# Group 1's rows and first mixing keys ahead of group 0's GLA pass, later gate weights, and scales spread as rounded halves

**Trace summary.** One profiled execution on the slowest core, in us unless ns is written; L12 is line 12 of the kernel. 1 busy time (PEld: TensorE's weight loads), 2 busy tenths in 40 slices (PEclk: granted clock), 3 DMA queues, 4 the chain that ended last, 5 costly groups with the idle time before them and its releaser, 6 DMA issues.

```text
span 725.0 us, 12204 instructions; the slowest of 8 cores (722.0 to 725.0 us)
## 1 busy us (share of the span) xinstructions
PE 707.7 (98%) x4790; PEld 643.8 (89%) x4790; DVE 545.4 (75%) x917; ACT 435.8 (60%) x825; POOL 149.0 (21%) x206
## 2 busy tenths in 40 slices
PE   6998999999999999999999999999999999999996
PEld 6997989999999998998978988998889999889984
DVE  2987898989898988985578886767666756666554
ACT  4776856565656566365654865757557755665542
POOL 8205134243335335804600010100000000000000
PEclk9999999999999999999999999999999999999999
DMA  8810215131512105453333356464464766666641
GB/s 196 166 25 35 60 60 60 59 60 60 60 60 60 60 1 174 117 175 117 129 105 117 118 158 204 147 218 128 148 171 140 227 197 184 186 194 175 209 135 58
DMA packets 47929, 89.77 MB, mean 124 GB/s; under 512 B 3392, under 2 KB 10736, under 8 KB 47744
## 3 DMA queue, kind: packets, MB, share of 16 engines
q1 hardware_dynamic: 46896, 87.21, 42.2%
q0 software_dynamic: 832, 1.78, 1.0%
q10 hardware_dynamic: 144, 0.00, 0.0%
HBM read 87.93 MB, written 1.05 MB: 123 GB/s over the span
## 4 chain that ended last, share of the span: by engine, by line
PE 92%; DMA 3%; DVE 2%; ACT 1%; issue 1%; SPq 0%; DVEq 0%; ACTq 0%
PE pair L1807 28%; PE pair L1809 28%; PE pair L1808 28%; DMA raw<-in_w_in 2%; DMA xr<-in_xrows 1%; DVE kc L1282 1%; PE pair L2082 1%; PE pair L1959 1%; PE pair L2097 1%; PE pair L2175 1%; PE pair L1950 1%; PE pair L1816 0%; PE pair L2254 0%; PE pair L2156 0%; DVE px L1388 0%
## 5 line engine op out<-in xcount | busy, mean ns | idle before, releaser
L1479 DVE SCALAR_TENSOR_TENSOR w_lo<-raw,gains,w_hi 128x512 fp32r<-128x512 f32 x176 | 130.5, 777 | 42.8 <-ACT w_hi L669 42.5
L669 ACT ACTIVATE w_hi<-raw,gains 128x512 fp32r<-128x512 f32 x176 | 120.9, 718 | 60.8 <-PE pair L1809 60.8
L1807 PE MATMUL pair<-xt_hi,w_hi 128*128 128x256 f32 (+1 forms) x384 | 108.1, 281 | 0.1
L1808 PE MATMUL pair<-xt_lo,w_hi 128*128 128x256 f32 (+1 forms) x384 | 107.7, 280 | 0.0
L1809 PE MATMUL pair<-xt_hi,w_lo 128*128 128x256 f32 (+1 forms) x384 | 107.6, 280 | 0.0
L1477 DVE TENSOR_TENSOR w_lo<-raw,w_hi 128x512 fp32r<-128x512 f32 x80 | 54.9, 691 | 48.7 <-ACT w_hi L669 48.7
L669 ACT ACTIVATE w_hi<-raw 128x512 fp32r<-128x512 f32 x80 | 50.3, 631 | 54.9 <-PE pair L1809 54.9
L1807 PE MATMUL pair<-xt_hi,wk_hi 128*128 128x260 f32 x256 | 73.2, 286 | 4.0 <-DVE wk_lo L1194 3.2
L1282 DVE SCALAR_TENSOR_TENSOR kc<-u,conv_w,kc 128x256 f32<-128x256 f32 x96 | 72.1, 791 | 1.6 <-ACT kc L669 0.3
L1807 PEld LDWEIGHTS pair<-xt_hi,w_hi 128*128 128x128 f32 x384 | 72.4, 188 | 0.7 <-issue 0.2
L1808 PEld LDWEIGHTS pair<-xt_lo,w_hi 128*128 128x128 f32 x384 | 72.4, 188 | 0.3
(11 more groups left out here) (370 smaller groups left out, 1847.0 us busy)
## 6 DMA issues: line engine op xcount, KB each, us to landing
raw<-in_w SPq DMA_DIRECT2D x64, 512.0 KB, 4.7
raw<-in_w_in SPq DMA_DIRECT2D x27, 512.0 KB, 4.5
raw<-in_xt SPq DMA_DIRECT2D x24, 260.0 KB, 6.0
xr<-in_xrows SPq DMA_DIRECT2D x4, 1024.0 KB, 5.2
raw<-in_wk_x SPq DMA_DIRECT2D x8, 512.0 KB, 5.0
raw<-in_w_out SPq DMA_DIRECT2D x8, 512.0 KB, 5.2
raw<-in_wq_x SPq DMA_DIRECT2D x8, 512.0 KB, 3.7
raw<-in_wv_x SPq DMA_DIRECT2D x8, 512.0 KB, 5.0
```

Of the source, the lines that this page charges most:

```text
L669: return nc.scalar.activation(to, src, func, **kw)
L1479: ins = stt(out=w_lo[:, n % RING, :], in0=src, scalar=gains[:, gain, kt:kt + 1], in1=hi, op0=ALU.mult, op1=ALU.subtract)
L1807: mm(dst, left_hi, right_hi, start=start, stop=False, skip_group_check=True)
L1808: mm(dst, left_hi, right_lo, start=False, stop=False, skip_group_check=True)
```

**Timings so far.**

| what | before |
|---|---|
| median of 3 runs | 728.56 us (725.7 to 776.45) |
| profiled execution | 726.68 us, its span on the slowest core 725.0 us |
| TensorE matmul busy | 707.7 us (98%) |
| TensorE weight loads busy | 643.8 us (89%) |
| VectorE busy | 545.4 us (75%) |
| ScalarE busy | 435.8 us (60%) |
| GpSimd busy | 149.0 us (21%) |
| mean granted TensorE clock by core | 0.992 to 0.998 |

**Computes.**

```python
h = rmsnorm(x, mix_norm_g[l])
u = h @ w_in[l]
mq, mk, mv, mo, mi, mf, gq, gk, gv, gr, ga = jnp.split(u, IN_SPLIT_IDX, axis=-1)
qk = jax.nn.silu(causal_conv(jnp.concatenate([mq, mk], axis=-1), conv_w[l], conv_b[l]))
...
log_i = (mi + mlstm_i_b[l]).astype(f32)
log_f = jax.nn.log_sigmoid((mf + mlstm_f_b[l]).astype(f32))
...
log_a = jax.nn.log_sigmoid((ga @ gla_wa2[l] + gla_ba[l]).astype(f32)) / GLA_TAU
...
# mLSTM state: C_new = decay * C + k^T (weights * v);  GLA state: S_new = exp(bL) * S + (k * exp(bL - b))^T v
x = x + jnp.concatenate([h_m, h_g], axis=-1) @ w_out[l]
# cross-attention, MLP, final rmsnorm
```

**Change tried.**

- Group 1's token rows are loaded behind the first eight pairs and ahead of the two halves of the GLA key weights. TensorE turns group 1's tokens and makes K011 before group 0's GLA and gate product, and puts parts of K231 between the gate and decay steps of group 0. ScalarE, VectorE and the order of the banks follow.
- The gate columns of w_in come in two transfers instead of three, behind the small constants, on GpSimd's queue and after the first pairs; they are scaled and split in gates_raw, and GpSimd copies them into group 7's own layout (wg) at group 2.
- The row scales are spread over the partitions by two rounded matmuls of 256 columns (high and rest of the diagonal) instead of one float32 matmul for each of two tiles.
- VectorE reads out G10 and takes group 1's decay minima before group 1's first convolution taps.

```diff
--- before.py
+++ after.py
...
-USES = [("XFa", 0, 2), ("XFb", 1, 2), ("K010", 3, 1), ("K230", 2, 1), ("rbc0", 0, 1), ("gx0", 1, 2), ("XGa", 0, 2),
-        ("XGb", 3, 2), ("rbc1", 2, 1), ("gT0", 0, 1), ("K011", 3, 1), ("z0", 2, 1), ("K231", 1, 1), ("gx1", 0, 2),
-        ("cols0", 2, 1), ("ekT0", 3, 2), ("KT0", 1, 2), ("G00", 2, 1), ("gT1", 0, 1), ("G10", 3, 1), ("z1", 0, 1),
-        ("H00", 1, 1), ("H10", 2, 1), ("H20", 3, 1), ("H30", 1, 1)]
+USES = [("XFa", 0, 2), ("XFb", 1, 2), ("K010", 3, 1), ("K230", 2, 1), ("rbc0", 0, 1), ("XGa", 1, 2), ("XGb", 0, 2),
+        ("K011", 3, 1), ("gx0", 2, 2), ("rbc1", 1, 1), ("K231", 1, 1), ("gT0", 0, 1), ("z0", 3, 1), ("gx1", 2, 2),
+        ("cols0", 0, 1), ("ekT0", 3, 2), ("KT0", 1, 2), ("G00", 0, 1), ("gT1", 2, 1), ("G10", 3, 1), ("z1", 2, 1),
+        ("H00", 1, 1), ("H10", 0, 1), ("H20", 3, 1), ("H30", 1, 1)]
...
         causal = sb("causal", [P, P])
-        ones = sb("ones", [P, P])
+        ones_r = sb("ones_r", [P, P], F32R)
+        ones = ones_r[:].bitcast(F32)
...
         rbc = sb("rbc", [P, 2, WIDE])
-        mbc = sb("mbc", [P, MEM])
...
         gate_cols = sb("gate_cols", [P, TILES, G_ROWS])
+        mbc = gate_cols[:].rearrange("p i n -> p (i n)")
...
         diag4 = sb("diag4", [HEADS, HEADS])
-        diag = sb("diag", [P, TILES, P])
+        diag_hi, diag_lo = sb("diag_hi", [P, TILES, P], F32R), sb("diag_lo", [P, TILES, P], F32R)
...
         in_px = ExitStack()
-        wg_raw = sb("wg_raw", [P, KT, G_PART], F32, in_px)
+        gates_raw = sb("gates_raw", [P, KT, N_GATES], F32, in_px)
...
         keys_added = sem("keys_added")
-        halo_ready, gates_beside, gt_lo_ready = sem("halo_ready"), sem("gates_beside"), sem("gt_lo_ready")
+        halo_ready, own_gates, gt_lo_ready = sem("halo_ready"), sem("own_gates"), sem("gt_lo_ready")
...
                 load_pair(k)
+            raw_loaded(sp, 1)
+            load_rows(1)
...
                 cut = slice(half * KT // 2, (half + 1) * KT // 2)
-                raw_loaded(sp, 1 + half)
+                raw_loaded(sp, 2 + half)
...
                              .rearrange("(k p) n -> p k n", p=P)).then_inc(wgk_in[half], 16)
-            load_rows(1)
...
             link(nc.gpsimd.memset(wa2[:], 0.0))
-            link(nc.gpsimd.memset(wg_raw[:], 0.0))
...
             nc.gpsimd.memset(small4[:], 0.0).then_inc(const_made, 1)
-            for to, col, n in ((R_I, C_MI, HEADS), (R_F, C_MF, HEADS), (R_A, C_GA, RANK)):
-                pool.dma_start(wg_raw[:, :, to:to + n], A["w_in"][:, col:col + n].rearrange("(k p) n -> p k n", p=P))\
-                    .then_inc(wg_in, 16)
...
             assert len(small) == N_CONST
+            raw_loaded(pool, 1)
...
                 pool.dma_start(dst, src).then_inc(const_in, 16)
+            for to, col, n in ((0, C_MI, 2 * HEADS), (2 * HEADS, C_GA, RANK)):
+                pool.dma_start(gates_raw[:, :, to:to + n], A["w_in"][:, col:col + n].rearrange("(k p) n -> p k n", p=P))\
+                    .then_inc(wg_in, 16)
...
-            pool.wait_ge(gate_w_lo, 1)
-            for side, first in ((wgk_hi, 0), (wgk_lo, G_PART)):
-                for to, src, n in ((0, R_I, HEADS), (HEADS, R_F, HEADS), (2 * HEADS, R_A, RANK)):
-                    ins = nc.gpsimd.tensor_copy(side[:, :, GKA + to:GKA + to + n],
-                                                wg[:, :, first + src:first + src + n].bitcast(F32))
-            ins.then_inc(gates_beside, 1)
+            def own_gate_weights():
+                pool.wait_ge(gate_w_lo, 1)
+                pool.wait_ge(wg_clear, 1)
+                inputs, forgets, rank = (GKA, HEADS), (GKA + HEADS, HEADS), (GKA + 2 * HEADS, RANK)
+                for side, to, (src, n) in ((wgk_hi, R_I, inputs), (wgk_hi, R_F, forgets), (wgk_hi, R_A, rank),
+                                           (wgk_hi, R_A2, rank), (wgk_lo, G_PART + R_I, inputs),
+                                           (wgk_lo, G_PART + R_F, forgets), (wgk_lo, G_PART + R_A, rank),
+                                           (wgk_hi, G_PART + R_A2, rank)):
+                    ins = nc.gpsimd.tensor_copy(wg[:, :, to:to + n], side[:, :, src:src + n].bitcast(F32))
+                ins.then_inc(own_gates, 1)
...
                     xt_low(g + 1)
+                if g == 2:
+                    own_gate_weights()
...
                     rows_squares(0)
-                if k == 3:
-                    act.wait_ge(gate_w, 1)
-                    act.wait_ge(wg_clear, 1)
-                    run(wg[:, :, 0:R_A2], wg_raw[:, :, 0:R_A2], ACT.Copy).then_inc(gate_w_hi, 1)
-                    again = wg[:].rearrange("p k (b n) -> p k b n", b=2)[:, :, :, R_A2:R_A2 + RANK]
-                    run(again, over(wg_raw[:, :, R_A:R_A + RANK].unsqueeze(2), [P, KT, 2, RANK]), ACT.Copy).then_inc(gate_w_hi, 1)
...
                     guess(("group", 0))
-            for kt in range(KT):
-                if kt % (KT // 2) == 0:
-                    act.wait_ge(wgk_in[kt // (KT // 2)], 16)
-                run(wgk_hi[:, kt, 0:GKA], wgk_raw[:, kt, :], ACT.Copy, scale=gains[:, N_MIX, kt:kt + 1]).then_inc(pre_hi, 1)
-            act.wait_ge(wa_in, 16 * (G_ROWS // G_BLOCK))
-            run(wa_r[:], wa2[:], ACT.Copy).then_inc(wa_hi, 1)
-            act.wait_ge(const_in, 16 * N_CONST)
+            def gla_weights(half):
+                act.wait_ge(wgk_in[half], 16)
+                for kt in range(half * KT // 2, (half + 1) * KT // 2):
+                    run(wgk_hi[:, kt, 0:GKA], wgk_raw[:, kt, :], ACT.Copy, scale=gains[:, N_MIX, kt:kt + 1]).then_inc(pre_hi, 1)
...
             rows_squares(1)
-            conv_start("K010", 0, kc, HEADS)
             guess(("group", 1))
-            keys_and_gates_out(0, range(0, 1))
...
                 turned_high(1, k)
+            gla_weights(0)
+            act.wait_ge(gate_w, 1)
+            run(wgk_hi[:, :, GKA:], gates_raw[:], ACT.Copy).then_inc(gate_w_hi, 1)
+            gla_weights(1)
+            act.wait_ge(const_in, 16 * N_CONST)
+            conv_start("K010", 0, kc, HEADS)
+            conv_start("K230", 1, kc, HEADS)
+            split_rows(0)
+            keys_and_gates_out(0, range(0, 1))
+            act.wait_ge(wa_in, 16 * (G_ROWS // G_BLOCK))
+            run(wa_r[:], wa2[:], ACT.Copy).then_inc(wa_hi, 1)
...
             row_logs(0)
-            conv_start("K230", 1, kc, HEADS)
-            split_rows(0)
+            decay_logs(0)
             weights(0)
-            decay_logs(0)
...
                 for i in range(TILES):
-                    ts(diag[:, i, :], ident[:], scale[:, i:i + 1], None, ALU.mult).then_inc(diag_ready, 1)
+                    link(ts(diag_hi[:, i, :], ident[:], scale[:, i:i + 1], None, ALU.mult))
+                    stt(out=diag_lo[:, i, :], in0=ident[:], scalar=scale[:, i:i + 1], in1=diag_hi[:, i, :].bitcast(F32),
+                        op0=ALU.mult, op1=ALU.subtract).then_inc(diag_ready, 1)
...
                     variance(("group", 0))
-                    dve.wait_ge(wg_in, 16 * 3)
-                    tt(wg_raw[:], wg_raw[:], over(gains[:, N_MIX, :].unsqueeze(2), [P, KT, G_PART]), ALU.mult)\
-                        .then_inc(gate_w, 1)
...
                     diagonals(rstd2[0])
-            dve.wait_ge(gate_w_hi, 1)
-            tt(wg[:, :, G_PART:G_PART + R_A2], wg_raw[:, :, 0:R_A2], wg[:, :, 0:R_A2].bitcast(F32), ALU.subtract)\
-                .then_inc(gate_w_lo, 1)
...
-            low_gla_weights(range(KT))
+            variance(("group", 1))
...
             conv_in("K230", 0, 1)
+            for k in range(KT // 2):
+                turned_low(1, k)
+            dve.wait_ge(wg_in, 16 * 2)
+            tt(gates_raw[:], gates_raw[:], over(gains[:, N_MIX, :].unsqueeze(2), [P, KT, N_GATES]), ALU.mult)\
+                .then_inc(gate_w, 1)
+            low_gla_weights(range(KT // 2))
+            dve.wait_ge(gate_w_hi, 1)
+            tt(wgk_lo[:, :, GKA:], gates_raw[:], wgk_hi[:, :, GKA:].bitcast(F32), ALU.subtract).then_inc(gate_w_lo, 1)
+            low_gla_weights(range(KT // 2, KT))
+            next_scale(1)
+            dve.wait_ge(const_in, 16 * N_CONST)
+            conv_taps(0, 0, kc, HEADS)
+            conv_taps(0, 1, kc, HEADS)
+            rbc_out(1)
+            conv_in("K011", 1, 0)
...
             tt(wa_r[last], wa2[last], wa_r[last].bitcast(F32), ALU.subtract).then_inc(wa_ready, 1)
-            dve.wait_ge(const_in, 16 * N_CONST)
-            variance(("group", 1))
-            conv_taps(0, 0, kc, HEADS)
-            next_scale(1)
-            for k in range(KT // 2):
-                turned_low(1, k)
-            rbc_out(1)
             gate_rests(0)
+            decay_mins(0)
...
             new_maximum(0)
-            decay_mins(0)
+            decay_sums(0)
             next_maximum(0)
-            conv_in("K011", 1, 0)
-            conv_taps(0, 1, kc, HEADS)
-            decay_sums(0)
             conv_in("K231", 1, 1)
-            split_rows(0)
...
             weigh_gla_keys(0)
```

(33 more changed lines are left out.)

**Predicted.** TensorE, busy for 98% of the span, was taken as the bound. Gains of 4.4 us (stall), 1 us (start) and 1 us (spread), the middle even, made 6.4 us; less 1 us for VectorE's backlog: 722 us, range 716.5 to 727.

**After the run.** The edit hardly moved the run time (+0.38%).

The changed kernel is slower. Its median is 729.34 us over 22 executions (727.58 to 736.62), beside 726.9 us for the kernel before on the same chips; the ratio is 1.0038 with a 95% interval of 1.0025 to 1.005. That is about 2.8 us more (0.0038 x 727), where 722 us was forecast.

The account below looks back on a forecast made before the run.

Parts of the forecast that it names:

- the wait for the later gate weights: First gate product waiting for its later weights, long enough to drop the clock; named only as a risk, with no term.
- the way to the other side: Group 1's decay turning stalled by VectorE's backlog, first gate product waiting for weights, clock dropping: near 732 us; slower by over 2%: 0.03.
- The gain at the start: TensorE's 3.2 us wait for wk_lo shrinks as the gate weights' small pieces move later, two instead of three: perhaps 1 us.
- The stall of the state sums: At 68 us, G10's copy and group 1's decay minima go before the taps, so TensorE should run through: 4.4 us.
- VectorE's backlog: VectorE starts group 1's taps about 4 us later; part of the stall may return before the decays are turned: 1 us off.
- The middle: At 35 us, half of K231 fills 1.1 us of TensorE idle, against perhaps 0.9 us waiting for VectorE's rests: about even.
- The wait for xt_lo: TensorE turning group 1's tokens straight after rbc0 may wait for VectorE's rests behind rbc_out and two conv_in: 0.9 us.
- The spread: Two matmuls of 256 columns take about 0.24 us against 0.36; nine spreads give 1 us, against a few extra VectorE operations.

**Why the prediction was wrong.**

**The main cause.** The change issues the gate and decay weights at 17.7 to 21 us instead of 4.3 to 13.9 us. There they share the 16 DMA engines with the four prefetches of group 2, which are issued from 16.6 us and not read before 53 us, and on some cores they land late. In the profiled execution that was core 6: gate weights 13.6 us after their issue, TensorE idle for 3.4 us, then more than 5 us at half clock, 727.5 us for that core and 722.0 us for core 2. For the other executions only the spans are known: in each of 21 the slowest core took 725.9 us or more, so that some core is hit in nearly every one is inferred. With only the prefetches held back until these weights had landed, the kernel went from 1.0038 of the time before to 0.997 (interval 0.9958 to 0.9981), about 4.9 us; with all of GpSimd's small transfers issued ahead of the prefetches again, to 0.9984 (0.9974 to 0.9995), 3.9 us.

**The step that failed: the wait for the later gate weights, put at nothing in the sum.** The forecast counted the later issue only as a gain of 1 us at the start. That the first gate product (the one that makes group 0's GLA keys and gate columns) could wait for these weights, with the clock falling behind it, it named as the way to the other side, at about 732 us, but the wait had no term in the sum and lay outside the range of 716.5 to 727 us. It is what came: 3.4 us on core 6 with half clock behind it, and 0.9 us on core 1. In the kernel before, GpSimd had issued all its early transfers by 14.4 us, and no engine waited for gate or decay weights.

**The gain at the start, forecast at 1 us.** The mean wait for the rests of the first key weights (wk_lo) did fall from 2.5 to 1.5 us. But with the two gate transfers back at the head of the queue it was 1.9 us, and with all small transfers issued without waiting for the first pairs, the gate weights at 9.2 to 10.2 us, it was 1.5 us again. At most 0.4 us of it is shown to come from the gate weights; where the rest comes from was not tried.

**One core was read, and the metric is the slowest of eight.** All terms were taken from one core. The median core did gain: 723.4 us before, 722.6 us after. The time rose since the distance from the median core to the slowest grew from 1.9 to 4.9 us. With the gate weights issued ahead of the small constants, at 11 to 14 us, and the decay weights still late, the executions split plainly: three of ten took 724.3 to 724.5 us, with no core over 722.8, and seven took 730.7 to 733.2, with at least one core at 728.9 or more.

**The stall of the state sums, forecast to give 4.4 us.** The cause was read rightly: the copy of G10 behind the taps. Its size was wrong. With VectorE's new order alone in the kernel before, the ratio was 0.9962 (0.9948 to 0.9975), 2.8 us, as the wait moved to ScalarE's copy of H20 (1.4 to 2.2 us). With that order alone the granted clock fell behind the wait on one core of eight, where it had fallen on seven before. In the changed kernel the wait was 2.5 us on every core, against 2.7 to 3.4 us before, and the clock fell on five of eight (to 0.66 on the slowest), so little of the term was left. The forecast took 1 us off for VectorE's backlog and looked for it at the decays; it came one sum later. Moving that copy forward as well brought nothing (730.38 us): the wait reappeared, 2.6 us, at the spread of group 2, whose diagonals come from VectorE behind the same taps and scans. The limit there is VectorE's list, not one copy in it.

**The middle, forecast as even.** The wait for xt_lo was forecast at 0.9 us and measured at 0.8. But further ones on all cores were not seen: 0.5 us for diag, 0.6 for edec, 0.4 for rbc and 0.3 for gk, 2.6 us with xt_lo, against the 1.1 us idle that was taken away, 1.5 us net. This is near the 1.7 us (0.9985 less 0.9962, of 727) by which the changed kernel with early gate weights stayed behind the kernel before with VectorE's order alone; the two differ in much else (the wait for H20's copy, 2.5 against 1.8 us in the mean, and the clock behind it, fallen on four cores against one), so it is an account and not shown part by part.

**The spread, forecast at 0.24 us.** Two matmuls of 256 columns took 0.24 us instead of 0.36. Right, and 1 us in all at most.

**The way to the other side.** Two waits were named, at about 732 us together: the turning of group 1's decays behind VectorE's backlog, and the first gate product for its later weights. The first did not come; no core of the profiled execution waits there. The second did, on the slowest core, and the time of 729.34 us lies between the forecast and that bound. The reason differs a little from the one given: not the later issue alone made the weights late, but the prefetches beside them.

The Trainium skill, "DMA: Bandwidth & Descriptors", section "Queues, rings and completion order", says that each engine takes turns between the queues it has work for, a packet at a time. The gate transfers landed after up to 13.6 us beside the prefetches and after 5.3 to 6.9 us on all cores with the prefetches held, which agrees. Why one core took 6.4 us and another 13.6 us beside the same prefetches stays open. The section "Rules for kernel authors" advises issuing a transfer early and waiting for it late; the two runs that brought the weights ahead of the prefetches agree, at 726.36 and 725.57 us against 729.34.

**What to carry to other kernels.**

A small transfer that is needed soon should be out before any bulk prefetch that isn't; where it can't be, hold the prefetch until it has landed: this one was issued 36 us ahead of its first use, and with it issued 10 us later the kernel was 4.9 us faster. When transfers are moved, ask of each on every core when it lands and when it is first used, and read the spread of the cores before the waits of one. When a copy is taken out from behind a long list on one engine, follow the chain on to the next result that the same list holds back: two copies moved here, and the wait stood each time one step further on.

**What was not expected of the hardware.**

- Packets of 1 KB kept all 16 DMA engines busy while moving little: a share of 0.99 at 42 GB/s from 26 to 44 us, on the slowest core with the gate weights ahead of the constants, which is 18 us x 16 / 745 packets = 0.39 us for each. Their size is not the reason. In the kernel before, in the same 18 us, core 6 moved 752 such packets at a share of 1.01, also 0.39 us each, and core 1 moved 667 at a share of 0.146, which is 0.06 us each. One prefetch of 260 KB took up to 25.5 us on that core 6, where nothing waited for it. What makes the packets slow on some cores wasn't tried.
- The same transfers in the same kernel differed twofold between cores: 6.4 to 13.6 us for gate weights. With the gate weights ahead of the constants, the four decay transfers of one core landed after 4.7 to 23.8 us.
- The same stall had different ends. In the kernel after, TensorE waited 2.5 us for the copy of H20 on all eight cores; the granted clock then fell on five of them, to between 0.66 and 0.80 over a slice of 5 us, and stayed at 1.00 on three.
- With the prefetches held, TensorE stopped for 2.1 to 3.1 us in the midst of group 0's decay transposes on three of eight cores, for nothing that the profile shows ("issue"). The held transfers were then still under way (DMA share 0.97 from 45 to 50 us on core 0). Whether the two hang together stays open.
